# Where the rows of a token's two expert picks are gathered and added in a top-2 mixture-of-experts trunk

### What is the reference?

```python
def _moe(x, router_w, wg, wu, wd):
    b, t, d = x.shape
    xf = x.reshape(b * t, d)
    logits = (xf @ router_w).astype(jnp.float32)
    top_val, top_idx = lax.top_k(logits, TOP_K)
    gates = jax.nn.softmax(top_val, axis=-1)
    combine = jnp.sum(jax.nn.one_hot(top_idx, N_EXPERTS, dtype=jnp.float32) * gates[..., None], axis=1)
    y = jnp.zeros((b * t, d), jnp.float32)
    for e in range(N_EXPERTS):
        y = y + combine[:, e:e + 1] * _swiglu(xf, wg[e], wu[e], wd[e]).astype(jnp.float32)
    return y.astype(x.dtype).reshape(b, t, d)
```

### What was edited?

Three of the six gathers (part 0, the lower row) move into the last pass but one, at slots 16, 22 and 28, with their adds at slots 23, 29 and 35. The other three stay in the last pass, at slots 7, 15 and 23, with adds at 14, 22 and 30. A token whose lower row is not stored yet when the first part is gathered gets gate 0 there. The second load takes the higher row, or, where that row belongs to the last pass, the lower one; its gate is chosen to fit. GpSimd computes these rows and gates once, ahead of the passes concerned. VectorE's last pass but one is written out instead of being an iteration of its loop.

```diff
--- before.py
+++ after.py
@@ -82,8 +82,8 @@
     assert ES % RAW == 0
     CHUNKS = NE + 6
     N_OVER = slice(NE + 6, NE + 7)
-    GATHER_AT = (7, 12, 17, 22, 27, 32)
-    ADD_AT = (12, 17, 22, 27, 32, 37)
+    GATHER_AT = ((16, 22, 28), (7, 15, 23))
+    ADD_AT = ((23, 29, 35), (14, 22, 30))
 
     def gate_slot(j):
         return 0 if j == 0 else 6 * j - 2
@@ -233,7 +233,12 @@
         out_gate = sb("out_gate", [TT, 2, 3], F32, moe)
         last_base = sb("last_base", [TT, 1], F32, moe)
         last_pos = sb("last_pos", [TT, 3], F32, moe)
-        early_gate = sb("early_gate", [TT, 3], F32, moe)
+        part_row = sb("part_row", [TT, 3], F32, moe)
+        part_row_i = sb("part_row_i", [TT, 3], I32, moe)
+        last_gates = sb("last_gates", [TT, 2, 3], F32, moe)
+        in_last = sb("in_last", [TT, 3], F32, moe)
+        in_prev = sb("in_prev", [TT, 3], F32, moe)
+        prev_pos = sb("prev_pos", [TT, 3], F32, moe)
         slot_id = sb("slot_id", [P, 1], F32, moe)
         cnt = sb("cnt", [P, NE], F32, moe)
         extra = sb("extra", [P, NE], F32, moe)
@@ -803,16 +808,27 @@
             pool.sem_inc(extra_done, 1)
 
             def gather_outputs(i, t, done):
+                rows = (out_row_i[:, 0], part_row_i)[i]
                 nc.gpsimd.indirect_dma_start(
                     out=og[:, i, t, :], out_offset=None, in_=obuf,
-                    in_offset=bass.IndirectOffsetOnAxis(ap=out_row_i[:, i, t:t + 1], axis=0)).then_inc(done, 16)
+                    in_offset=bass.IndirectOffsetOnAxis(ap=rows[:, t:t + 1], axis=0)).then_inc(done, 16)
 
             pool.wait_ge(out_rows_done, 1)
             link(nc.gpsimd.tensor_scalar(last_base[:], eids_f[0:TT, N_OVER], -float(P), -float(P * NE), ALU.mult, ALU.add))
             link(nc.gpsimd.tensor_scalar(last_pos[:], out_row[:, 1, :], last_base[:, 0:1], None, ALU.add))
             pool.dma_start(last_row.rearrange("(p t) -> p t", p=TT), last_pos[:]).then_inc(last_sent, 16)
-            link(nc.gpsimd.tensor_scalar(early_gate[:], last_pos[:], 0.0, None, ALU.is_lt))
-            link(nc.gpsimd.tensor_tensor(early_gate[:], early_gate[:], out_gate[:, 1, :], ALU.mult))
+            link(nc.gpsimd.tensor_scalar(in_last[:], last_pos[:], 0.0, None, ALU.is_ge))
+            link(nc.gpsimd.tensor_scalar(prev_pos[:], out_row[:, 0, :], last_base[:, 0:1], None, ALU.add))
+            link(nc.gpsimd.tensor_scalar(in_prev[:], prev_pos[:], -float(P), None, ALU.is_ge))
+            link(nc.gpsimd.tensor_tensor(part_row[:], out_row[:, 0, :], out_row[:, 1, :], ALU.subtract))
+            link(nc.gpsimd.tensor_tensor(part_row[:], part_row[:], in_last[:], ALU.mult))
+            link(nc.gpsimd.tensor_tensor(part_row[:], part_row[:], out_row[:, 1, :], ALU.add))
+            link(nc.gpsimd.tensor_copy(part_row_i[:], part_row[:]))
+            link(nc.gpsimd.tensor_tensor(in_prev[:], in_prev[:], out_gate[:, 0, :], ALU.mult))
+            link(nc.gpsimd.tensor_tensor(last_gates[:, 0, :], out_gate[:, 0, :], in_prev[:], ALU.subtract))
+            link(nc.gpsimd.tensor_tensor(last_gates[:, 1, :], in_prev[:], out_gate[:, 1, :], ALU.subtract))
+            link(nc.gpsimd.tensor_tensor(last_gates[:, 1, :], last_gates[:, 1, :], in_last[:], ALU.mult))
+            link(nc.gpsimd.tensor_tensor(last_gates[:, 1, :], last_gates[:, 1, :], out_gate[:, 1, :], ALU.add))
             link(nc.gpsimd.iota(slot_id[:], pattern=[[0, 1]], base=0, channel_multiplier=1,
                                 allow_small_or_imprecise_dtypes=True))
             pool.wait_ge(last_sent, 16)
@@ -821,12 +837,13 @@
             nc.gpsimd.tensor_scalar(sel_t[:].rearrange("s (t p) -> s t p", t=3), last_bc.rearrange("s (p t) -> s t p", t=3), slot_id[:, 0:1], None, ALU.is_equal).then_inc(sel_t_done, 1)
 
             last = last_pass(pool)
-            pool.wait_ge(o_stored, last * 16 + 32)
-            for q, at in enumerate(GATHER_AT):
-                pool.wait_ge(lo_done, last * ES + (MOE_BASE + at + 1))
-                pool.sem_inc(og_turn, 1)
-                pool.wait_ge(og_turn, q + 1)
-                gather_outputs(q // 3, q % 3, og_landed[q // 3][q % 3])
+            for i in (0, 1):
+                pool.wait_ge(o_stored, last * 16 + (16, 32)[i])
+                for t, at in enumerate(GATHER_AT[i]):
+                    pool.wait_ge(lo_done, last * ES + (MOE_BASE + at + 1 - (1 - i) * ES))
+                    pool.sem_inc(og_turn, 1)
+                    pool.wait_ge(og_turn, 3 * i + t + 1)
+                    gather_outputs(i, t, og_landed[i][t])
 
 
         def splitter(eng, split):
@@ -1613,7 +1630,7 @@
                 nc.vector.scalar_tensor_tensor(yt[:, t, :], og[:, i, t, :], gates[:, t:t + 1], yt[:, t, :],
                                                ALU.mult, ALU.add).then_inc(y_added, 1)
 
-            def expert_pass(p, final=False):
+            def expert_pass(p, part=None):
                 def after(i):
                     for j in range(NJ):
                         c = p * NJ + j
@@ -1643,17 +1660,16 @@
                         gathered_lo(p)
                     else:
                         after(i - 2)
-                    if final and i in ADD_AT:
-                        q = ADD_AT.index(i)
-                        if q == 3:
-                            dve.wait_ge(sel_t_done, 1)
-                        add_gathered(q // 3, q % 3, (out_gate[:, 0], early_gate)[q // 3])
+                    if part is not None and i in ADD_AT[part]:
+                        dve.wait_ge(sel_t_done, 1)
+                        add_gathered(part, ADD_AT[part].index(i), last_gates[:, part])
 
             expert_pass(0)
             last = last_pass(dve)
-            with dve.Fori(1, last) as p:
+            with dve.Fori(1, last - 1) as p:
                 expert_pass(p)
-            expert_pass(last, final=True)
+            expert_pass(last - 1, part=0)
+            expert_pass(last, part=1)
 
             def out_low(i):
                 dve.wait_ge(o_hi_done, i + 1)
```

### What did one profiled run look like?

The page is one execution under the profiler, slowest core; times in us unless marked ns, Lnnn a source line. Parts: engine busy times, 40 slices in busy tenths (PEclk is TensorE's granted clock), DMA queues, the critical chain, the costliest instruction groups (busy, mean ns, idle before and its releaser), DMA issues.

```text
span 1477.9 us, 21173 instructions
## 1 busy us (share of the span) xinstructions
PE 1448.6 (98%) x7903; PEld 1256.8 (85%) x7903; DVE 1180.1 (80%) x976; ACT 914.1 (62%) x740; POOL 215.4 (15%) x225
## 2 busy tenths in 40 slices
PE   9999999999999999999999999999999999999996
PEld 8789999999979878888888888888888888888874
DVE  5877655544685689888888888888898888889996
ACT  5253333333224587777777777777777777777764
POOL 2555000002344047500000000000000000000320
PEclk9999999999999999999999999999999999999998
DMA  7757995343284499999999999999999999999993
GB/s 209 201 173 225 328 290 166 113 161 115 68 263 154 137 356 400 389 390 385 393 376 384 381 375 379 381 384 379 387 370 374 385 393 361 382 394 376 381 375 129
DMA packets 249573, 453.14 MB, mean 307 GB/s; under 512 B 9620, under 2 KB 99796, under 8 KB 249518
## 3 DMA queue, kind: packets, MB, share of 16 engines
q1 hardware_dynamic: 244912, 441.81, 83.9%
q0 software_dynamic: 2960, 9.73, 2.0%
q10 hardware_dynamic: 1646, 0.85, 0.2%
HBM read 425.99 MB, written 26.37 MB: 306 GB/s over the span
## 4 chain that ended last, share of the span: by engine, by line
PE 63%; DVE 3%; ACT 2%; issue 1%; DMA 1%; DVEq 0%; ACTq 0%
PE ps L1697 20%; PE ps L1699 20%; PE ps L1698 20%; PE ps L2103 2%; DVE w_lo L524 1%; ACT w_hi L519 1%; DMA raw<-in_moe_w_up_dram 1%; PE ps L2083 0%; PE ps L1956 0%; DVE yt L1679 0%; DVE act_f L1607 0%; PE ps L1985 0%; DVE w_lo L1338 0%; PE ps L1903 0%; DVE w_lo L504 0%
## 5 line engine op out<-in xcount | busy, mean ns | idle before, releaser
L524 DVE TENSOR_TENSOR w_lo<-raw,w_hi 128x2048 fp32r<-128x2048 f32 x336 | 764.0, 2289 | 106.4 <-ACT w_hi L519 105.2
L519 ACT ACTIVATE w_hi<-raw 128x2048 fp32r<-128x2048 f32 x334 | 639.8, 1916 | 123.2 <-PE ps L1699 114.1
L1697 PE MATMUL ps<-w_hi,xg_hi 128*128 128x512 f32 x896 | 350.1, 391 | 2.2 <-DVE xg_lo L1600 2.0
L1699 PE MATMUL ps<-w_hi,xg_lo 128*128 128x512 f32 x896 | 348.7, 389 | 0.0
L1698 PE MATMUL ps<-w_lo,xg_hi 128*128 128x512 f32 x896 | 348.7, 389 | 0.0
L1697 PEld LDWEIGHTS ps<-w_hi,xg_hi 128*128 128x128 f32 x896 | 168.2, 188 | 38.9 <-DVE w_lo L524 3.1
L1699 PEld LDWEIGHTS ps<-w_hi,xg_lo 128*128 128x128 f32 x896 | 168.2, 188 | 35.2
L1698 PEld LDWEIGHTS ps<-w_lo,xg_hi 128*128 128x128 f32 x896 | 168.2, 188 | 34.5
L1697 PE MATMUL ps<-x_hi,w_hi 128*128 128x336 f32 x580 | 186.0, 321 | 3.6 <-DVE x_lo L1322 1.8
L1699 PE MATMUL ps<-x_hi,w_lo 128*128 128x336 f32 x580 | 183.5, 316 | 0.0
L1698 PE MATMUL ps<-x_lo,w_hi 128*128 128x336 f32 x580 | 183.4, 316 | 0.0
(11 more groups left out here) (289 smaller groups left out, 1559.8 us busy)
## 6 DMA issues: line engine op xcount, KB each, us to landing
raw<-in_moe_w_gate_dram SPq DMA_DIRECT2D x112, 1024.0 KB, 8.1
raw<-in_moe_w_up_dram SPq DMA_DIRECT2D x112, 1024.0 KB, 8.5
raw<-in_moe_w_down_dram SPq DMA_DIRECT2D x112, 1024.0 KB, 8.2
raw<-in_w_in_dram SPq DMA_DIRECT2D x11, 1024.0 KB, 7.7
raw<-in_ffn_w_gate_dram SPq DMA_DIRECT2D x11, 1024.0 KB, 5.9
raw<-in_ffn_w_up_dram SPq DMA_DIRECT2D x11, 1024.0 KB, 6.2
raw<-in_w_out_dram SPq DMA_DIRECT2D x8, 1024.0 KB, 6.7
obuf<-ones SPq DMA_DIRECT2D x15, 512.0 KB, 8.0
```

What stands on the lines that cost most here:

```text
L519: nc.scalar.activation(hi, r, ACT.Copy).then_inc(hi_done, 1)
L524: nc.vector.tensor_tensor(lo, r, hi.bitcast(F32), ALU.subtract).then_inc(lo_done, 1)
L1697: nc.tensor.matmul(out, a_hi, b_hi, start=start, stop=False)
L1699: return nc.tensor.matmul(out, a_lo, b_hi, start=False, stop=stop)
```

### How long did it take before?

| | us |
|---|---|
| time, median of 3 runs (lowest to highest) | 1481.25 (1480.19 to 1481.49) |
| the profiled execution, its own time | 1479.71 |
| its span in the profile | 1477.9 |
| TensorE (PE) busy | 1448.6 (98%) |
| VectorE (DVE) busy | 1180.1 (80%) |
| ScalarE (ACT) busy | 914.1 (62%) |
| GpSimd (POOL) busy | 215.4 (15%) |

### What was expected?

The prediction took TensorE to bound the passes, with 2.06 us of gaps only in the last; about 1.2 us would go and nothing be lost before: 1481.25 - 1.2 = 1480.0 us, range 1478.6 to 1481.8.

### Faster or slower?

Change in run time: +1.4%.

| | before | after |
|---|---|---|
| time, median of 4 runs (lowest to highest), us | 1481.37 (1480.19 to 1481.89) | 1503.01 (1501.54 to 1504.09) |
| the profiled execution, span in the profile, us | 1479.71, 1477.9 | 1502.79, 1501.0 |

The changed kernel is slower: ratio 1.0144, 95% interval 1.0131 to 1.0157, or 21.6 us.

The account below looks back on a forecast made before the run.

Parts of the forecast that it names:

- The change removes no work.: Last two passes: six adds (7.7 us on VectorE) and six gathers (2.75 MB) stay; three of each move one pass back.
- TensorE bounds the passes (118.00 of 118.00 us busy): Two passes before the last: TensorE never idle, VectorE 104.43 us, ScalarE 89.5; only the last pass has gaps, 2.06 us.
- of the 2.06 us of gaps in the last pass about 1.2 us go, and nothing is lost in the pass before: Last pass: TensorE's 1.2 us of waits for `w_lo` vanish; the pass before still fits, VectorE at 108.3 of 118 us.
- the strongest way to the other side: 1.38 MB of gathers delay the weight loads by 3.6 us: Last pass but one: gathers at 380 GB/s delay TensorE, ending about 1484.9 us; slower by over 0.2% got 0.07.
- GpSimd's extra operations and VectorE's written-out pass are free: GpSimd's operations on 112x3 tiles run hundreds of microseconds ahead of use; VectorE's written-out pass does the same instructions.

Follow-up runs that it names:

- e6: The changed kernel plus 96 unused bytes ahead of slot_id, every later tile 256 bytes behind its place in the kernel before: 1480.19 us, ratio 0.9983.
- e2: The changed kernel plus an unused tile of 32 bytes ahead of slot_id, operands shifted 192 bytes against the kernel before: 1487.66 us, ratio 1.0031.
- e1: The kernel before plus only an unused tile of 160 bytes ahead of slot_id: 1503.70 us, ratio 1.0143.
- e3: The kernel before plus 32 unused bytes ahead of xg_hi and 32 ahead of act_s; xg shifted by 32, ft by 64: 1502.20 us, ratio 1.0135.
- e4: The kernel before plus 32 unused bytes ahead of slot_id and 32 ahead of xg_hi; xg and ft shifted by 64: 1503.87 us, ratio 1.0152.
- e5: The kernel before plus 64 unused bytes ahead of xg_hi and 192 ahead of act_s; xg shifted by 64, ft by 256: 1500.07 us, ratio 1.0113.

### Why was the prediction wrong?

The prediction was 1480.0 us (1478.6 to 1481.8), "within 0.2%" at 0.86; measured were 1503.01 us, against 1481.37 us for the kernel before.

**The main cause.** The change declares new small tiles ahead of TensorE's stationary operands (the 128x128 blocks loaded ahead of each matmul: `xg_hi` and `xg_lo`, the tokens of a pass, and `ft_hi` and `ft_lo`, the experts' inner values) and shifts these by 160 bytes in each partition, from remainder 128 to remainder 32 modulo 256 bytes. At that address each of the 504 large matmuls of a pass starts 233.4 ns after the one ahead of it, where it was 226.8 to 228.1 ns, and in the passes ahead of the last TensorE has no idle time that could take this up (118.00 of 118.00 us busy). A plain pass went from 118.50 to 121.56 us, and all eight passes grew, the last least (121.65 to 122.57). Shown by two runs: the old kernel with an unused tile of 160 bytes and nothing else took 1503.70 us (ratio 1.0143, 1.0128 to 1.0159), and the full change with 96 unused bytes, which make the shift 256, took 1480.19 us (ratio 0.9983, 0.9974 to 0.9992).

**Step: "The change removes no work."** The sum held the instructions, waits and bytes moved, and took it that the unchanged matmuls of the unchanged passes keep their duration. This is the step that failed: the term that it put at nothing was 3.06 us in each plain pass, at 6.6 ns for a matmul. The diff showed the new tiles, and nobody asked what lies behind them. The six passes ahead of the last two, which stood outside the argument, brought 18.5 of the 22.8 us by which the passes grew in the trace.

**Step: TensorE bounds the passes (118.00 of 118.00 us busy).** Right for the passes ahead of the last, and the reason that 6.6 ns for each matmul came through nearly in full: 504 x 6.6 ns x 8 passes = 26.6 us at the most, 21.6 us measured. The difference lies mainly in the last pass and in the 168 matmuls with ft, which had been at 228.1 ns and not at 226.8.

**Step: of the 2.06 us of gaps in the last pass about 1.2 us go, and nothing is lost in the pass before.** The direction was right for the kernel with its old addresses, the terms were off. The gaps in the kernel before are 1.2 us of waits for `w_lo` and, at 1433.6 us and so 26 us ahead of the pass's end, one of 0.8 us for `act_f`, which VectorE makes too; the forecast took the rest for a hand-over at the end of the pass:

```profile
PE ps L2103 <- DVE act_f L1607: 0.8, 1, 0.8
```

With the change and a shift of 256 bytes the waits for `w_lo` fell to 0.7 us and that for `act_f` stayed at 0.8, so TensorE's gaps fell from 2.06 to 1.50 us. The last pass fell by more, from 121.65 to 119.97 us (-1.7), while the last but one, in which nothing was to be lost, grew from 118.50 to 119.57 (+1.1): 0.6 us net by one trace of each kernel, 1.2 to 3.9 us by the interval of the timed runs. That this kernel's 1480.19 us is where 1480.0 was forecast is partly luck: the kernel before took 1482.95 us beside it, so the gain was 2.8 us and not 1.2. Where the timed gain beyond 0.6 us lies isn't shown. The last pass may hold it: in five kernels with the old work it took 1.1 to 4.9 us longer than a plain pass of the same trace, in three with the change 1.0 to 1.5.

In the kernel as changed no such gain can be seen: its ratio of 1.0144 lies among those of the three kernels that have the old work and slow matmuls throughout (1.0135 to 1.0152). Its last pass takes 122.57 us, theirs 122.67, 123.10 and 124.68. Why these three differ among themselves stays open.

**Step, the strongest way to the other side: 1.38 MB of gathers delay the weight loads by 3.6 us.** Wrong in this size. With the matmuls at their old pace the pass that got the gathers, at a DMA share of 1.03, grew by 1.1 us. ScalarE waits 1.6 us for two weight loads in it, and TensorE's weight load 1.4 us for `w_lo` in three places, where the kernel before has neither. It wasn't separated how much of the 1.1 us is DMA and how much VectorE's three adds (3.8 us): with the operands at remainder 64 that pass grew by 0.7 us with no wait for a DMA. An outcome at 1503 us was reached by a way that was not on the list.

**Step: GpSimd's extra operations and VectorE's written-out pass are free.** Borne out for the plain passes: with both present and the shift made 256 bytes, they take 118.5 us, as before.

**The rule of 64 bytes, the first theory after the result.** It fell. The changed kernel with 32 unused bytes (operands at multiples of 64) was forecast at about 1479 us and took 1487.66; the old kernel with its stationary operands at another multiple of 64 was forecast at 1481.4 and took 1503.87. What all layouts fit is the operand's start modulo 256 bytes: 128 is the fast remainder, 64 costs about 2 ns for each matmul, and 32, 160 and 192 cost 6.6 (for matmuls that read xg; those that read ft start from 228.1). One rest is not explained: ft at remainder 128 once took 229.5 ns and not 228.1. The run with xg shifted by 64 bytes and ft by 256 shows that it is each matmul's own stationary operand: 233.4 ns for those that read xg, 229.5 ns for those that read ft, in the same passes.

What stays open: why the address matters, the pace at remainders 0, 96 and 224, and whether 256 is the whole period (only shifts of 0 and 256 share a remainder here). In the passes the moving operand's address was never changed, so these runs alone do not tell the operand's own remainder from its distance to the moving one. The dense layers don't decide it. There the stationary operand is `w_hi` or `w_lo`, each at remainder 128, and the slices of the moving one (`x_hi`, at 140832 in every kernel here, slices 1344 bytes apart) start at remainders 32, 96, 160 and 224. In the kernel before, from 149.80 us on, each of eight slices in a row takes 0.46 to 0.47 us for its three matmuls (24 of them up to 153.49 us, 153.8 ns each). So the moving operand's own remainder made no difference among these four. Whether 153 to 154 ns is the fast or the slow pace of 336 columns was not shown: no other layout of the dense layers was tried.

### What carries over to other kernels?

This diff declared small tiles and so moved the tiles behind them by 160 bytes, which cost 21.6 us. When a diff declares tiles, compare the starts of TensorE's stationary operands in the two programs before the sum is made. If they differ, time the change also with padding that keeps the operands' old remainder modulo 256: here 96 unused bytes, a shift of 256, brought the matmuls back to 226.8 ns. New small tiles declared behind the large ones might do as well; that was not tried. Where TensorE is the bound, read its rate (instructions in a window, start to start) and not its busy share: from 1000 to 1100 us both kernels were busy for 100.00 us, with 458 matmuls before and 443 after. And before a slower variant is thrown away, look whether stages that the change doesn't touch grew too: here the plain passes, at 121.56 us for 118.50, told at once that the idea had not been what was measured.

### What did the runs show of the hardware?

- In these kernels the start address of the stationary fp32r operand changed the pace of a 128x128x512 matmul at the same granted clock of 1.00 (the moving operand stayed at remainder 128). From start to start, with operand `xg`: 226.8 ns at remainder 128 modulo 256 bytes (before, e6), 229.0 ns at 64 (e2), 233.3 to 233.4 ns at 32 (after, e1), 160 (e3) and 192 (e4, e5).
- The profile's weight load record doesn't show it: LDWEIGHTS of `xg` and `ft` is 188 ns in all these kernels. Nor does a wait or the clock: from 1000 to 1100 us TensorE is busy for 100.00 of 100.00 us at a granted clock of 1.00 at either pace.
- Six new tiles of 12 or 24 bytes for each partition, against one that went, cost 1.4% of the time of the whole kernel (ratio 1.0144; 1.0143 with an unused tile of 160 bytes alone, e1).
